# RWKV block inverse: order of transposes, first products and closing products within a level

### Which function is being tuned?

```python
def wkv7_scan(r, w, k, v, a, bb, reverse):
    ...
    def step(state, inp):
        r_t, w_t, k_t, v_t, a_t, b_t = inp
        sa = jnp.einsum('bhvk,bhk->bhv', state, a_t)
        state = state * w_t[:, :, None, :] + sa[..., None] * b_t[:, :, None, :] + v_t[..., None] * k_t[:, :, None, :]
        y = jnp.einsum('bhvk,bhk->bhv', state, r_t)
        return state, y
    ...
    _, y = lax.scan(step, s0, seq, reverse=reverse)
    return jnp.moveaxis(y, 0, 1)
```

### Which lines change?

In levels 1 to 5 TensorE's order goes from `yl0 tt0 yl1 tt1 tl0 tl1` to `tt0 tt1 yl0 yl1 tl0 tl1` (the digit is the half), and ScalarE's copies from `yl0 tt0 yl1 tt1` to `tt0 tt1 yl0 yl1`. Behind levels 1, 2 and 3 of steps 1 to 3, `u1`, `x2` or `u2` of the step before now comes ahead of the key products instead of behind them. The list of groups, and with it the turn of the bank pairs, follows. The instructions and their sizes are the same.

```diff
 def levels_of(j, lv):
-    out = []
-    for h in HALVES:
-        out += [(f"yl{j}{lv}{h}", 1, "pair"), (f"tt{j}{lv}{h}", 1, "pair")] if lv else []
-    return out + [(f"tl{j}{lv}{h}", 1, "pair") for h in HALVES]
+    return [(f"{x}{j}{lv}{h}", 1, "pair") for x in (("tt", "yl", "tl") if lv else ("tl",)) for h in HALVES]
...
 def core_pieces(j, lv):
     out = []
+    if j and lv in (1, 2, 3):
+        out += tail_groups(j - 1, TAIL_AT[lv])
     if lv < 4:
         out += [key_products(j, 1, lv // 2 * 2)[lv % 2]]
-    if j and (lv < 5 or STEPS[j - 1][1] == 0):
+    if j and (lv in (0, 4) or lv == 5 and STEPS[j - 1][1] == 0):
         out += tail_groups(j - 1, TAIL_AT[lv])
...
             def level(j, lv):                      # ScalarE
                 for h in HALVES if lv else ():
+                    evict_turned(Tt[h], G[f"tt{j}{lv}{h}"])
+                for h in HALVES if lv else ():
                     evict_pair(Yb[h], G[f"yl{j}{lv}{h}"])
-                    evict_turned(Tt[h], G[f"tt{j}{lv}{h}"])
...
                 for h in HALVES:                   # TensorE
+                    n = G[f"tt{j}{lv}{h}"]
+                    free(n)
+                    pe.wait_ge(*when_read(G[f"tl{j}{lv - 1}{h}"]))
+                    turn(n, T_rows[h])
+                for h in HALVES:
                     n = G[f"yl{j}{lv}{h}"]
                     free(n)
-                    pe.wait_ge(*when_read(G[f"tl{j}{lv - 1}{h}"]))
                     four_tiles(n, left(h), blocks(Tc[h]))
-                    n = G[f"tt{j}{lv}{h}"]
-                    free(n)
-                    turn(n, T_rows[h])
...
                     level(j, lv)
+                    for h in HALVES:
+                        if j and lv in (1, 3):
+                            block_solve(j - 1, h, TAIL_AT[lv])
+                        if j and lv == 2:
+                            x_finish(j - 1, h)
                     if lv < 4:
                         products(j, 1, lv // 2, lv % 2)
                     for h in HALVES:
                         if j and lv == 0:
                             x_start(j - 1, h)
-                        if j and lv in (1, 3):
-                            block_solve(j - 1, h, TAIL_AT[lv])
-                        if j and lv == 2:
-                            x_finish(j - 1, h)
```

### What does the profiler show before the change?

The page is one execution under the profiler, slowest core; times in us unless marked ns, Lnnn a source line. Parts: engine busy times, 40 slices in busy tenths (PEclk is TensorE's granted clock), DMA queues, the critical chain, the costliest instruction groups (busy, mean ns, idle before and its releaser), DMA issues. The chain is left out here.

```text
span 1377.5 us, 24975 instructions
## 1 busy us (share of the span) xinstructions
PE 1328.0 (96%) x10772; PEld 1012.3 (73%) x10772; DVE 869.5 (63%) x1455; ACT 354.0 (26%) x755; POOL 119.6 (9%) x184
## 2 busy tenths in 40 slices
PE   7999999999999998899999999998999999999999
PEld 6868548689995444469998467847778765999943
DVE  4577612567778347538898567458444364798973
ACT  2311200312221014412332013703432331233300
POOL 5745000000000001010000000031000000000000
PEclk9999999999999999999999999999999999999999
DMA  8433224335444724045444543400011042454452
GB/s 303 173 129 134 104 91 153 130 138 184 175 145 171 249 73 166 0 153 184 175 145 171 206 160 123 184 1 3 4 33 34 27 160 91 154 183 147 161 183 92
DMA packets 16733, 182.30 MB, mean 132 GB/s; under 512 B 1648, under 2 KB 3952, under 8 KB 6000
## 3 DMA queue, kind: packets, MB, share of 16 engines
q1 hardware_dynamic: 14320, 175.12, 35.0%
q10 hardware_dynamic: 2304, 5.59, 1.1%
HBM read 179.65 MB, written 1.05 MB: 131 GB/s over the span
## 5 line engine op out<-in xcount | busy, mean ns | idle before, releaser
L1697 PE MATMUL banks<-xn,arena 128*128 128x128 f32 x1440 | 165.7, 275 | 0.0
L1697 PEld LDWEIGHTS banks<-xn,arena 128*128 128x128 f32 x1440 | 163.2, 192 | 0.0
L1714 PE MATMUL banks<-arena 128*128 128x512 f32 x264 | 122.0, 592 | 0.0
L1697 PE MATMUL banks<-hT,weight_ring 128*128 128x128 f32 x960 | 116.5, 275 | 0.0
L1697 PEld LDWEIGHTS banks<-hT,weight_ring 128*128 128x128 f32 x960 | 111.8, 192 | 0.0
L1423 PE MATMUL banks<-weight_ring,arena 128*128 128x512 f32 x224 | 98.7, 597 | 0.8 <-ACT arena L1313 0.8
L1714 PEld LDWEIGHTS banks<-arena 128*128 128x128 f32 x264 | 49.8, 190 | 60.7 <-issue 60.7
L1714 PE MATMUL banks<-weight_ring,arena 128*128 128x512 f32 x198 | 93.3, 592 | 0.0
L2642 DVE SCALAR_TENSOR_TENSOR arena<-arena,prm 128x255 f32<-128x255 f32 x200 | 87.4, 479 | 5.4 <-ACT arena L1068 3.6
L1423 PEld LDWEIGHTS banks<-weight_ring,arena 128*128 128x128 f32 x224 | 42.8, 193 | 51.9 <-issue 50.3
L3060 DVE COPY_PREDICATED weight_ring<-masks,banks 128x512 f32<-128x512 uint8 x48 | 35.1, 734 | 66.7 <-PE banks L2004 60.2
(11 more groups left out here) (443 smaller groups left out, 2204.7 us busy)
## 6 DMA issues: line engine op xcount, KB each, us to landing
weight_ring<-in_wall SPq DMA_DIRECT2D x81, 2048.0 KB, 8.2
weight_ring<-in_wall SPq DMA_DIRECT2D x2, 1024.0 KB, 7.2
x<-in_x_tok ACTq DMA_DIRECT2D x2, 512.0 KB, 4.6
arena<-in_mem_tok SPq DMA_DIRECT2D x1, 1024.0 KB, 17.4
arena<-in_wall SPq DMA_DIRECT2D x1, 1024.0 KB, 5.0
arena<-in_wide SPq DMA_DIRECT2D x2, 512.0 KB, 4.5
out_y<-x ACTq DMA_DIRECT2D x4, 256.0 KB, 2.0
arena<-in_masks ACTq DMA_DIRECT2D x1, 896.0 KB, 9.4
```

The source lines that it names most:

```text
L1697: ins = mm(b_(n)[:, j * P:(j + 1) * P], lhsT=weights[:, kb, j * P:(j + 1) * P], rhs=features_[:, kb, :], start=opens and j == 0 and kb == ...
L1714: ins = mm(b_(n), lhsT=a, rhs=b, start=pair == 0, stop=pair == FB // 2 - 1)
```

### How long did it take before?

| what | value |
|---|---|
| median of 3 runs | 1378.9 us (1376.38 to 1379.53) |
| profiled execution, its own time | 1379.52 us |
| its span | 1377.5 us |
| TensorE busy over the span | 1328.0 us (96%) |
| the mixer's recurrence, 925 to 1106 us of the span: TensorE busy, by stages | 31.19 of 35, 12.31 of 13, 40.52 of 43, 43.52 of 46, 42.57 of 44 us |
| VectorE busy in the same stages | 30.77, 6.73, 21.99, 20.96, 12.94 us |
| ScalarE busy in the same stages | 11.82, 3.61, 16.43, 18.45, 16.54 us |
| one group of key products: TensorE, then its eviction by VectorE | 1.13 us, 1.30 us |
| one copy of `yl` or `tt` by ScalarE | 0.59 to 0.62 us |

### Did it help?

The edit hardly moved the run time (-0.18%).

| | before | after |
|---|---|---|
| median | 1378.59 us (20 runs) | 1376.64 us (20 runs) |
| ratio of the times | | 0.9982, interval 0.9975 to 0.9989 |
| profiled execution, its own time | 1379.52 us | 1374.7 us |
| its span | 1377.5 us | 1372.7 us |
| the recurrence, from its first level to the last `ys` | 201.21 us (928.86 to 1130.07) | 198.82 us (928.11 to 1126.93) |

The ratio is worth 2.5 us (1.0 less 0.9982, times 1378.6), 1.5 to 3.4 us by its interval. One execution of before took 4783.82 us, and two of the ten of a later variant (first products ahead, kinds side by side) took 1963.02 and 3484.55 us: such runs stand among the runs and in the medians, and are not used in the ratios.

The account below looks back on a forecast made before the run. The prediction took TensorE, busy over nine tenths of the time, as the bound; its terms (-0.5, -0.6, +0.6, +0.5 us) summed to zero within its errors, but it took -0.6 us: 1378.3 us, range 1375.3 to 1380.3.

Parts of the forecast that it names:

- TensorE is the bound, its waits are small, no instruction goes away: Where the change acts: TensorE busy over nine tenths of the time, ScalarE wait 3.1 us over 20 levels, instructions unchanged.
- An undisturbed level gains 0.13 us: 0.2 us from the transposes side by side, less 0.07 us for a later copy: Levels without a VectorE wait: about 0.13 us gained each, about four such levels, -0.5 us in all.
- Seven levels behind key products alone lose 0.07 us each: Levels waiting for VectorE's key-product eviction: saving swallowed, about 0.07 us lost each, +0.5 us over seven.
- The step that failed: Levels waiting for VectorE at the first first-product: the saving is swallowed and about 0.07 us lost.
- Behind the block solves `u1` and `u2` the wait at the level's head goes and comes back two groups later, a gain of 0.1 us: Levels behind `u1` and `u2`: head wait returns two groups later, 0.1 us gained; six levels, -0.6 us.
- Behind the solve piece `x2` a loss of 0.2 us: Levels behind `x2`: a wait arises where there was none, 0.2 us lost; three levels, +0.6 us.
- The four terms: Over the 20 levels: undisturbed -0.5 us, behind a block solve -0.6, behind `x2` +0.6, behind key products alone +0.5.

### Why was the prediction right or wrong?

**The main cause.** A 64x64 matmul group and a full 128x128 transpose group cost TensorE about 0.15 us extra each time it goes from one to the other, and the new order has one such change inside a level where the old one had four. That made the recurrence 2.4 us shorter (201.21 to 198.82). Where TensorE waits for nothing, two adjacent product groups start 0.49 to 0.52 us apart, where a product group followed by a transpose group took 0.63; a transpose group costs 0.44 us ahead of another one and 0.59 ahead of a product. With only the order inside the levels changed, a level that waits for nothing went from 3.90 to 3.54 us, the 20 levels from 81.6 to 78.3 us, and the kernel to a ratio of 0.9977 (0.9968 to 0.9986), at least the whole gain of the change (0.9982). With the transposes in front but the kinds still in turn it was 1.0001, and with the first products in front but kinds side by side 0.9988: it is the adjacency that pays, not what comes first. Put a lone transpose between the two closing products of each level, and the recurrence is 7.0 us longer, where the transpose's own 0.11 us would have made 2.2. Eight more 64x64 matmuls at the same place lengthened a level as much (0.41 against 0.39 us), but as 16 records of 0.027 us with nothing added at their borders; the transpose has 0.15 us ahead of it and 0.26 us behind it. By the Trainium skill, TensorEngine Tiling (Array Packing), Key Properties, changing the tiling mode, and not just the tile, drains the TensorE; the traces agree that such a change costs, 0.14 to 0.17 us each, and do not show what the time goes into.

**"TensorE is the bound, its waits are small, no instruction goes away": held.** The instructions are 24975 in both. In the recurrence the path is TensorE's queue with short waits.

**"An undisturbed level gains 0.13 us: 0.2 us from the transposes side by side, less 0.07 us for a later copy": the term was mis-sized, since it saw one new pair of neighbours of three.** Transposes side by side do save what was said, 0.2 us (1.18 to 0.97). But the two first products also became neighbours, and the second of them a neighbour of the first closing product, and the prediction let each first product cost 0.62 us as before: with the pause taken off, the two fell from 1.25 to 0.95 us. In the first level of the second step the closing products fell by another 0.13 us, since the change also put a block solve of 64x64 matmuls behind them, in place of key products. The loss on the later copy was real and larger than said: the pause ahead of a closing product grew from 0.37 to 0.52 us between matmul starts, and TensorE's waits there from 3.1 to 6.1 us over the 20 levels. The level measured 0.50 us less (3.90 to 3.40), and 0.36 us less where key products still follow. ScalarE's copies themselves had become cheaper in pairs, 1.08 us for two instead of 0.60 for one. By the Trainium skill, ScalarE: Activation LUTs, What ACT_TABLE_LOAD costs, back-to-back ACTIVATEs overlap by about 93 ns; the trace agrees, with about 0.1 us (two of 0.60 in 1.08).

Not every level that waited for nothing before gained this much. The first level of the third step and the last of the fourth went from 3.90 to 3.80 and 3.81 us only: their first products start 0.84 and 0.69 us behind the start of the second transpose group, where it is 0.53 in an undisturbed level, in the one case with a wait of 0.24 us for ScalarE that the prediction did not have.

**"Seven levels behind key products alone lose 0.07 us each": wrong.** Levels 1 to 5 of the first step went from 4.23, 4.16, 3.90, 4.16, 5.22 to 4.12, 4.05, 3.78, 4.05, 5.22 us. The step that failed is the same: with the start of the first product fixed by VectorE, the saving was said to be swallowed, but the changes of kind behind that point went as well.

**"Behind the block solves `u1` and `u2` the wait at the level's head goes and comes back two groups later, a gain of 0.1 us": right in kind.** The stretch from `u1` to the next level fell from 2.54 to 2.24 us, and that level had the wait inside, 3.92 us where it is 3.60 with the solves left in place. So the move won 0.30 us ahead of the level and cost 0.32 us in it, beside the order change. With the solves moved alone the kernel was at 1.0001 (0.9992 to 1.0010). This part of the change brought nothing that the times show.

**"Behind the solve piece `x2` a loss of 0.2 us": the sum is right.** The stretch ahead of the level went from 1.94 to 2.13 us and the level stayed at 3.94. Half of the story was missing: with `x2` left in its old place the stretch is 2.14 us as well, which fits that the level now begins with transposes where 64x64 products had followed `x2` without a change of kind, while the level is 3.59 us. Stretch and level together are 5.88 us before, 5.73 with the order alone and 6.07 after: the order gains 0.15 us there and the move costs 0.34.

**The sum.** -0.6 us was forecast, -2.5 us came (1.5 to 3.4). It stayed within 0.2% and inside the range. The four terms added up to about zero. The -0.6 us was taken in place of it because the saved time might show in more levels than were counted: it did, but no term sized that. The wide range carried the forecast, and that the number fell inside it is in part luck.

**What stays open.** How much of the 2.5 us is the clock's is not settled. The recurrence itself ran at full clock in every trace, and was 2.4 us shorter in the one profiled execution of each kernel. But behind it, near 1134 us, the trace before has 3.4 us at half clock that the trace after has not: from the end of the recurrence to the end of the span it is 247.4 us with that stretch and 245.8 us without, 1.7 us apart. Among the other traces the stretch is missing with the order inside the levels alone, with the first products in front side by side, and with the solves moved alone, though there no level order changed; it is there with transposes in front but kinds in turn, and with either group put between the closing products. So it does not hang on the shorter levels alone; what brings it on is not shown. Over all runs, the mean granted clock of the changed kernel was 0.996 in 8 of 20, which took 1372.78 to 1375.47 us, and 0.993 to 0.995 in the other 12, which took 1375.98 to 1378.31 us. It was 0.996 in 7 of 10 with the levels' order alone, in 3 of 10 with the first products in front side by side, in 1 of 5 with the lone transpose added, and in none of 42 runs of the kernel before, none of 12 with the solves moved alone and none of 10 with transposes in front but kinds in turn. That mean also counts half-clock stretches elsewhere (near 74 and 545 us in every trace, near 565 us in three), so it does not tell which one a run lacked. By the Trainium skill, TensorE: Matmul & The Clock Gate, What's actually happening, the clock is set by how busy the array has been; here the wait of TensorE ahead of the stretch was as long with the stretch as without it (2.55 and 2.56 us).

### What carries over to other kernels?

Where small tiled matmuls and full-array transposes come in turn, put groups of one kind side by side; here each change saved was worth about 0.15 us where TensorE waits for nothing, and a level held up by VectorE's evictions gained 0.11 us in all. Price a reordering by the distance of starts of two neighbouring groups of the same kind, for every pair that becomes neighbours, and not by the distance in the old order. When the gate behind a reordered part is an eviction into a rotation of banks, moving work ahead of it shifts the wait to the next user of that bank.

### What did the runs show of the hardware?

TensorE stops inside a group of matmuls in some of the traces and not in others, for no wait that the profile names. Such pauses stand in `ss` products (the update of the state), block solves and closing products. With the order inside the levels alone changed, one such pause was 0.91 us between two matmul starts:

```profile
1050.87 0.28 PE L2151 MATMUL banks<-arena 128*64 128x64 f32 x2
...
1051.84 0.33 PE L2149 MATMUL banks<-arena 128*64 128x64 f32 x2 [0.68 <-issue]
```

The changed kernel had one of 0.51 us, and no `ss` group of the trace before had one. Two such groups, 0.4 and 1.1 us longer than without a pause (2.06 us), are why the recurrence of the order alone reads 199.69 us though its levels are the shortest. Its closing products hold shorter ones too (0.33 us near 991 us). The cause was not looked for.

How densely 64x64 matmuls start depends on the positions they use: records that go round all four positions start 0.015 us apart (32 in 0.49 us), those that alternate between two of them 0.027 us apart. The groups of level 0 use two positions as well, and theirs start 0.031 us apart (64 in 2.01 us).
